# A hybrid encoder layer on eight cores: dense weights cast straight into their on-chip slots, and own token columns selected on chip

**Profile.** One profiled execution on the slowest core, in us unless ns is written; L12 is line 12 of the kernel. 1 busy time (PEld: TensorE's weight loads), 2 busy tenths in 40 slices (PEclk: granted clock), 3 DMA queues, 4 the chain that ended last, 5 costly groups with the idle time before them and its releaser, 6 DMA issues.

```text
span 2548.7 us, 39068 instructions; the slowest of 8 cores (2535.0 to 2548.7 us)
## 1 busy us (share of the span) xinstructions
PE 1891.8 (74%) x10676; PEld 859.0 (34%) x10676; DVE 1297.6 (51%) x2821; ACT 1427.3 (56%) x2296; POOL 230.3 (9%) x246
## 2 busy tenths in 40 slices
PE   4764444665888777878788777898878888866795
PEld 2431122333443332433333333333323333323342
DVE  0100014535455554467766755556474564565686
ACT  1200112322565665767877577889668798943462
POOL 1000000100000000001111100111010021110131
PEclk9977677777898876898999888999889999987897
DMA  9799976753242104411121421221141112142232
GB/s 165 128 160 143 156 136 127 115 97 76 50 79 49 27 15 152 110 52 52 67 69 47 143 101 29 73 70 67 59 160 48 55 65 79 65 145 83 83 133 92
DMA packets 59757, 230.78 MB, mean 91 GB/s; under 512 B 7248, under 2 KB 25248, under 8 KB 45216
## 3 DMA queue, kind: packets, MB, share of 16 engines
q0 software_dynamic: 19952, 104.19, 22.9%
q1 hardware_dynamic: 35248, 122.01, 14.0%
q10 hardware_dynamic: 4352, 2.10, 0.3%
HBM read 272.55 MB, written 51.25 MB: 127 GB/s over the span
## 4 chain that ended last, share of the span: by engine, by line
PE 43%; ACT 14%; DVE 13%; DMA 13%; issue 12%; another core or an unknown queue 3%; ACTq 1%; DVEq 1%; POOL 0%; SPq 0%; POOLq 0%
PE PS L864 9%; PE PS L479 6%; PE PS L962 5%; ACT ARENA L1147 4%; PE PS L856 4%; PE PS L823 3%; DMA ARENA<-ckt 3%; PE PS L807 3%; ACT ARENA L1143 3%; PE PS L827 2%; DMA ARENA<-xot 2%; PE PS L842 2%; DMA sgr<-ARENA 2%; DMA mk_o<-ARENA 2%
## 5 line engine op out<-in xcount | busy, mean ns | idle before, releaser
L864 PE MATMUL PS<-ARENA 128*128 128x512 bf16 (+1 forms) x2080 | 444.3, 367 | 48.0 <-DVE ARENA L1726 32.0
L1143 ACT ACTIVATE ARENA<-PS 128x1024 f32<-128x1024 f32 (+4 forms) x333 | 299.8, 900 | 201.1 <-PE PS L810 92.6
L1241 ACT ACTIVATE ARENA<-PS 128x1024 bf16<-128x1024 f32 (+3 forms) x320 | 287.5, 898 | 72.2 <-PE PS L827 65.4
L479 PE MATMUL PS<-ARENA 128*128 128x512 bf16 (+1 forms) x1096 | 275.2, 407 | 57.1 <-DMA ARENA<-w_v 32.7
L1147 ACT ACTIVATE ARENA<-ARENA 128x1024 bf16<-128x1024 f32 (+4 forms) x333 | 310.6, 933 | 1.3
L864 PEld LDWEIGHTS PS<-ARENA 128*128 128x128 bf16 x2080 | 190.1, 102 | 274.6 <-issue 107.1
L1626 DVE TENSOR_TENSOR ARENA<-ARENA 128x1024 bf16<-128x1024 bf16 (+3 forms) x288 | 174.3, 605 | 121.2 <-ACT ARENA L1147 86.7
L1900 POOL TENSOR_TENSOR ARENA<-ARENA 128x512 f32<-128x512 f32 (+1 forms) x88 | 147.4, 1675 | 717.3 <-DVE ARENA L1751 717.3
L807 PE MATMUL PS<-ARENA,KT 64*128 64x512 bf16 (+3 forms) x640 | 161.3, 371 | 58.6 <-ACT ARENA L1241 58.0
L962 PE MATMUL PS<-ARENA 128*128 128x512 bf16 (+1 forms) x748 | 182.2, 395 | 29.7 <-DVE ARENA L1762 29.6
L1302 ACT ACTIVATE ARENA<-PS,CONVP 128x512 f32<-128x512 f32 (+1 forms) x220 | 151.4, 699 | 87.3 <-PE PS L864 71.2
(11 more groups left out here) (189 smaller groups left out, 2254.3 us busy)
## 6 DMA issues: line engine op xcount, KB each, us to landing
ARENA<-w_up SPq DMA_DIRECT2D x40, 1024.0 KB, 5.0
ARENA<-xu POOLq DMA_DIRECT2D x16, 1024.0 KB, 13.3
ARENA<-w_dn SPq DMA_DIRECT2D x16, 1024.0 KB, 4.9
ARENA<-lnp POOLq DMA_DIRECT2D x24, 512.0 KB, 5.2
w_up<-w_up POOLq DMA_DIRECT2D x10, 1024.0 KB, 34.7
ARENA<-xot POOLq DMA_DIRECT2D x16, 512.0 KB, 8.7
ARENA<-w_o SPq DMA_DIRECT2D x8, 1024.0 KB, 5.8
ARENA<-w_q SPq DMA_DIRECT2D x8, 1024.0 KB, 5.8
```

The costliest lines, as they stand in the source:

```text
L479: ins = pe.matmul(PS[0:rows, b, :], xt(kc), wt[:, kc, :], start=kc == 0, stop=kc == 7)
L864: ins = pe.matmul(PS[:, b, 0:n], wslot(*wkey)[:, kc, fc * 128:(fc + 1) * 128], XT[:, kc, c0:c0 + n], start=kc == 0, stop=kc == 7)
L1143: act.activation(out=EXPZ_of(z, rows), in_=z, func=AF.Exp, scale=0.125).then_inc(*mark("expz", *key))
L1241: act.activation(out=ATT[it["x"]][:, :, it["q0"]:512], in_=z_of(it), func=AF.Exp, scale=0.125).then_inc(*read_mark("z", *it["job"]))
```

**Old kernel.**

| | us |
|---|---|
| median of 3 timed runs | 2634.7 |
| the three runs | 2577.54, 2634.7, 2665.75 |
| the profiled execution, device time | 2550.26 |
| its span, slowest core (the eight: 2535.0 to 2548.7) | 2548.7 |
| mean granted TensorE clock of that core | 0.861 |

**Computes.**

```python
def retention(q, k, v, s0, chunk):      # o_t = sum_{m<=t} gamma_h^(t-m) q_t k_m^T v_m (+ decayed state)
    ...
def stick_breaking_block(q, k, v, q_pos, k_pos):
    z = jnp.einsum('bhqd,bhkd->bhqk', q, k).astype(jnp.float32) * (SB_DH ** -0.5)
    valid = k_pos[None, :] < q_pos[:, None]
    log_fail = jnp.where(valid, jax.nn.log_sigmoid(-z), 0.0)
    after = lax.cumsum(log_fail, axis=3, reverse=True) - log_fail
    a = jnp.where(valid, jnp.exp(jax.nn.log_sigmoid(z) + after), 0.0)
    return jnp.einsum('bhqk,bhkd->bhqd', a, v.astype(jnp.float32)).astype(v.dtype)
...
def trunk_layer(x, mem_k, mem_v, ret_s0, sb_k_past, sb_v_past, conv_past, past_len, ...):
    rq, rk, rv, rg, sq, sk, sv = jnp.split(x @ w_in, IN_SPLITS, axis=-1)
    ...
    ro, ret_state = retention(rq, rk, rv, ret_s0, min(CHUNK, t))
    ro = ro * lax.rsqrt(jnp.mean(jnp.square(ro), -1, keepdims=True) + RMS_EPS)
    ro = merge_heads(ro.astype(x.dtype)) * jax.nn.silu(rg)
    ...
    so = merge_heads(stick_breaking_attention(sq, k_all, v_all, pos))
    mix = jnp.concatenate([ro, so], axis=-1) @ w_o
    x = layer_norm(DN_ALPHA * x + mix, ln1_g, ln1_b)
    x = layer_norm(DN_ALPHA * x + memory_attention(x, mem_k, mem_v, w_q_mem, w_o_mem), ln2_g, ln2_b)
    f, conv_state = conv_ffn(x, conv_past, w_up, conv_w, conv_b, w_down)   # (silu(a) * g) @ w_down
    x = layer_norm(DN_ALPHA * x + f, ln3_g, ln3_b)
    return x, sk, sv, ret_state.astype(ret_s0.dtype), conv_state
```

**Patch.** The separate conversions into HBM and the second load of them in the first dense part are gone. In that part GpSimd's queue loads each block from its float32 input, with the cast, straight into its `WS` slot; SyncE's queue then stores the slot to the scratch tensor, from which dense parts 1 to 3 load as before. GpSimd issues the load of block i+3 behind the unit that uses block i last, once that unit's matmuls are through and the store of block i has landed. The three slots now lie over the retention weights, so that the first three blocks are loaded ahead of the second fence, as soon as the last retention projections have read what they overwrite.

The `xot` input is gone too. VectorE makes `XO` from the two halves of `X8` with four operations of 128x1024 elements for a piece: the one half times `f`, then the other times `1-f` plus that (`f` is 0 or 1 for a core). The next load into that `X8` buffer waits for it. Smaller parts: the first weight and the first piece are loaded in halves, the constants `C16` later, the memory value weights one step earlier and the second of them over another block, and the memory keys and values are read back before the second fence.

```diff
@@ -202,15 +201,16 @@
     X8 = [pa([128, 8, 512], BF16) for _ in range(2)]
+    a_w3 = pa.at
+    WIN = {cb: pa([128, 8, 512], BF16) for cb in (1, 2, 0)}
     XO = pa([128, 8, 256], BF16)
     XMT, SGM = pa([128, 8, NM], BF16), pa([128, 512], BF16)
-    WIN = {cb: pa([128, 8, 512], BF16) for cb in (1, 2, 0)}
     a_own = pa.at
-    for cb in (3, 4, 5, 6):
+    for cb in (3, 6, 4, 5):
         WIN[cb] = pa([128, 8, 512], BF16)
     STGK, STGV = [pa([128, 2, 512], F32) for _ in range(2)], [pa([128, 4, 256], F32) for _ in range(2)]
     SGS, SQS = [pa([128, 512], BF16) for _ in range(2)], [pa([128, 4, 256], BF16) for _ in range(2)]
-    MW = {(0, 0): pa([128, 8, 512], BF16), (0, 1): pa([128, 8, 512], BF16), (1, 0): WIN[5], (1, 1): WIN[6]}
+    MW = {(0, 0): pa([128, 8, 512], BF16), (0, 1): pa([128, 8, 512], BF16), (1, 0): WIN[5], (1, 1): WIN[4]}
     MEMT, MKS, MVS = pa([128, 8, 256], BF16), pa([128, 8, 256], BF16), pa([128, 2, D], BF16)
@@ -238,22 +238,23 @@
     assert pa.at <= SB_AT
-    pa = Place(a_x8)
+    pa = Place(a_x8 + 8192)
     SRS, SR16 = pa([128, 2, 512], F32), pa([128, 2, 512], BF16)
     SCM = KBF[0][:, 0, 0:4 * NM].rearrange("p (h q) -> p h q", h=4)
 
     pb = Place(0)
     MKT, MV = pb([128, 8, 256], BF16), pb([128, 2, D], BF16)
+    XB, LNG = [pb([128, D], BF16) for i in range(2)], pb([128, D], F32)
+    assert pb.at == a_w3
+    WS = [pb([128, 8, 512], BF16) for _ in range(3)]
     BND = pb([128, 44, 32], F32)
     MIXR = pb([128, 4, 4, 128], BF16)
-    XB = [pb([128, D], BF16) for i in range(2)]
-    WS = [pb([128, 8, 512], BF16) for _ in range(3)]
     X = pb([128, 5, D], F32)
     XT = pb([128, 8, 608], BF16)
     d_h = pb.at
     HT = pb([128, HR, 576], BF16)
     QMT = piece(d_h, [128, 8, 608], BF16)
-    LNG, LNB = pb([128, D], F32), pb([128, D], F32)
+    LNB = pb([128, D], F32)
     OTM = pb([128, 8, NM], BF16)
@@ -303,11 +304,13 @@
         i = WI[key]
-        return after("%s%d" % ("w" if WL[i][5] else "wc", i % 3), i)
+        return after("%s%d" % ("w" if key[0] else "wc", i % 3), i)
 
@@ -383,6 +386,24 @@
 
+    def weight_of(u):
+
+        kind, a = u[0], u[1:]
+        if kind in ("wo", "om"):
+            return [WI[0, {"wo": "w_o", "om": "w_om"}[kind], a[1]]]
+        if kind in ("q", "qm"):
+            return [WI[0, "w_q", a[0] // 4]]
+        if kind in ("up", "upm"):
+            return [WI[0, a[1], a[0] // 4]]
+        if kind == "dn":
+            return [WI[0, "dn", a[1], a[0]]]
+        return [WI[0, "cache", i] for i in range(2)] if kind in ("ms", "mo") and a[0] == 4 else []
+
+    used_last = {i: u for _, u in dense_units(0) for i in weight_of(u)}
+    LAST_USE = {}
+    for i, u in sorted(used_last.items()):
+        LAST_USE.setdefault(u, []).append(i)
+
     def spread(work, tokens):
@@ -483,11 +504,15 @@
                 b = claim("a", "sk", u, i)
-                if i == 0:
+                if i == 0 and u == 0:
+                    pe.wait_ge(*after("win5h"))
+                    pe.wait_ge(*after("x8h"))
+                if i == 0 and u:
                     pe.wait_ge(*after("x8%d" % (u % 2), u))
-                    if u == 0:
+                for kc in range(8):
+                    if i == u == 0 and kc == 4:
                         pe.wait_ge(*after("win5"))
-                for kc in range(8):
+                        pe.wait_ge(*after("x80", 0))
                     ins = pe.matmul(PS[:, b, :], WIN[5][:, kc, i * 128:(i + 1) * 128], x8[:, kc, :], start=kc == 0, stop=kc == 7)
@@ -976,7 +1001,7 @@
 
-        return full(*w_last.get(i - 3, ("none",))) if i >= 3 else after("fence", "b")
+        return full(*w_last.get(i - 3, ("none",)))
 
@@ -1380,8 +1405,27 @@
 
+        def own_columns(n):
+
+            src = X8[n % 2][:, :, :].rearrange("p k (i a c) -> p k i a c", i=2, a=2)
+            dst = XO[:, :, :].rearrange("p k (i c) -> p k i c", i=2)
+            if n:
+                dve.wait_ge(*(full("g", 2 * n - 1) if n < 9 else full("q", 2 * (n - 9) + 1)))
+            dve.wait_ge(*after("x8%d" % (n % 2), n))
+            for i in range(2):
+                ins = dve.tensor_scalar(out=dst[:, :, i, :], in0=src[:, :, i, 1, :], scalar1=FO, scalar2=None, op0=ALU.mult)
+            ins.then_inc(*mark("xo_f", n))
+            dve.wait_ge(*after("xo_f", n))
+            for i in range(2):
+                ins = dve.scalar_tensor_tensor(out=dst[:, :, i, :], in0=src[:, :, i, 0, :], scalar=FS, in1=dst[:, :, i, :], op0=ALU.mult,
+                                               op1=ALU.add)
+            ins.then_inc(*mark("xo", n))
+
         def project_first(u):
             x = u % 2
+            if u == 0:
+                dve.wait_ge(*after("x8h"))
+                own_columns(0)
             for i in range(2):
@@ -1400,6 +1444,8 @@
                 copy(STGV[x][:, i, :], PS[:, bank("sv", u, i), 0:256], "sv", u, i)
+            if u < 7:
+                own_columns(u + 1)
 
@@ -1423,6 +1469,8 @@
         def project_second(u, j):
+            if j == 4:
+                own_columns(8 + u)
             if j >= 4:
@@ -1779,55 +1827,64 @@
                 pool.wait_ge(*after("pe_end", *(("p1", n - 2) if n < 10 else ("p2", n - 10))))
+                pool.wait_ge(*after("xo", n - 2))
             pool.dma_start(out=X8[n % 2][:, :, :], in_=xu[n % 8]).then_inc(*dma_mark("x8%d" % (n % 2), n))
 
-        def load_xo(n):
-            if n:
-                pool.wait_ge(*(full("g", 2 * n - 1) if n < 9 else full("q", 2 * (n - 9) + 1)))
-            pool.dma_start(out=XO[:, :, :], in_=xot[n % 8]).then_inc(*dma_mark("xo", n))
-
-        def convert(lo, hi):
-            for n, (key, (src, dst)) in enumerate(WB.items()):
-                if lo <= n < hi:
-                    pool.dma_start(out=dst, in_=src).then_inc(*dma_mark("cv%d" % (n // 4), n))
+        def load_weight(i):
+
+            key, nm, src, nk, ncols, wb = WL[i]
+            flat = WS[i % 3].rearrange("p k n -> p (k n)")
+            if nm == "cache":
+                n = key[2]
+                pool.dma_start(out=flat[:, 0:2048].rearrange("p (a b) -> p a b", a=8), in_=cmk[n]).then_inc(*dma_mark("wc%d" % (i % 3), i))
+                pool.dma_start(out=flat[:, 2048:4096].rearrange("p (a b) -> p a b", a=2), in_=cmv[n]).then_inc(*dma_mark("wc%d" % (i % 3), i))
+            else:
+                pool.dma_start(out=flat[:, 0:nk * ncols], in_=WB[wb][0]).then_inc(*dma_mark("wc%d" % (i % 3), i))
+
+        def next_weight(i):
+
+            if i < len(SLOT0):
+                pool.wait_ge(*w_free(i))
+                if WL[i - 3][1] != "cache":
+                    pool.wait_ge(*after("wb%d" % (i % 3), i - 3))
+                load_weight(i)
 
         def init():
-            load_win(5)
-            load_x8(0)
-            load_xo(0)
-            load_win(4)
-            pool.dma_start(out=C16[:, :], in_=cb16).then_inc(*dma_mark("c16"))
-            for cb in (3, 6):
+            for k0, k1, nm, x0 in ((0, 4, "win5h", "x8h"), (4, 8, "win5", "x80")):
+                pool.dma_start(out=WIN[5][:, k0:k1, :], in_=w_in[5, :, k0:k1, :]).then_inc(*dma_mark(nm))
+                pool.dma_start(out=X8[0][:, k0:k1, :], in_=xu[0, :, k0:k1, :]).then_inc(*(dma_mark(x0) if k0 == 0 else dma_mark(x0, 0)))
+            for cb in (4, 3, 6):
                 load_win(cb)
             load_x8(1)
             pool.dma_start(out=XMT[:, :, :], in_=xmt).then_inc(*dma_mark("xmt"))
 
         def project_first(u):
-            load_xo(u + 1)
             load_x8(u + 2)
             if u == 0:
                 pool.dma_start(out=MEMT[:, :, :], in_=memt).then_inc(*dma_mark("memt"))
+                pool.dma_start(out=C16[:, :], in_=cb16).then_inc(*dma_mark("c16"))
             if u in (1, 2):
                 pool.dma_start(out=MW[0, u - 1][:, :, :], in_=WD["w_k"][u - 1].rearrange("p (k n) -> p k n", k=8)).then_inc(*dma_mark("mw0%d" % (u - 1)))
             if u in (3, 4, 5):
                 load_win((1, 2, 0)[u - 3])
-            if u >= 1:
-                convert(2 * (u - 1), 2 * u)
-            if u == 7:
+            if u == 6:
                 for cbk in range(2):
-                    pool.wait_ge(*full(*(("sk", 7, 3), ("sv", 7, 3))[cbk]))
+                    pool.wait_ge(*full(*(("sk", 7, 3), ("sq", 7, 1))[cbk]))
                     pool.dma_start(out=MW[1, cbk][:, :, :], in_=WD["w_v"][cbk].rearrange("p (k n) -> p k n", k=8)).then_inc(*dma_mark("mw1%d" % cbk))
 
         def project_second(u, j):
-            if j == 7:
-                if u < 6:
-                    load_x8(u + 10)
-                if u < 5:
-                    convert(14 + 2 * u, 16 + 2 * u)
+            if j == 7 and u < 6:
+                load_x8(u + 10)
+            if j == 7 and u == 7:
+                pool.wait_ge(*full("rk", 7, 3))
+                load_weight(0)
+                pool.wait_ge(*after("pe_end", "p2", 7))
+                load_weight(1)
 
         def retention_step(u, j):
-            if j == 3 and u < 7:
-                load_xo(u + 9)
```

(40 more changed lines are left out.)

**After the run.** The kernel now needs 7.3% less time.

| | before | changed |
|---|---|---|
| median of the timed runs, us | 2606.12 (4 runs, 2553.38 to 2665.75) | 2376.12 (4 runs, 2372.25 to 2392.16) |
| ratio, with its 95% interval | | 0.9274 [0.9169, 0.9378] |
| span of the profiled execution, slowest core, us | 2548.7 | 2376.7 |
| mean granted TensorE clock of that core | 0.861 | 0.887 |

The changed kernel takes about 7% less. The two medians are further apart than the ratio, because in some runs of before one half of the chip was slower, and the ratio leaves those out. Of its own starting median, 2634.7 us, the forecast was 0.947 and its range 0.915 to 0.975, and the measured ratio of 0.927 lies inside.

A forecast was written before the change was run, and what follows sets the result against it. Up to about 400 us DMA was taken as the bound, then TensorE. Minus 110, minus 33, plus 8, plus 15 and minus 5 made minus 125 us: profiled 2550 to 2425 us, timed 2635 to about 2500; predicted 2495 us, 2410 to 2570.

The forecast's parts named there:

- minus 110: First part, 100 to 400 us: this stretch of 300 us was to shrink to about 190 us.
- 117 us for TensorE after 100 us: First part, 100 to 400 us: TensorE's 152 us of work at clock 0.74, rescaled to clock 0.96.
- stores, the last weights and the drain stay: First part, 100 to 400 us: reason for letting the stretch take about 190 us when TensorE's work needs 117.
- 7.4 us per MB: First 400 us: GpSimd's queue takes 314 us for 42.58 MB, used as the price of transfers removed.
- 136 us of queue time removed: First part: 14 MB of conversions and nine own-column loads of 0.5 MB, 18.5 MB, leave GpSimd's queue.
- The 8 us that the prediction charged VectorE: Second part: delay from VectorE's four added operations per piece, plus 8 us; in the first part it is nearly idle.
- minus 33 us for ten conversions gone: 400 to 550 us: TensorE's 84 busy us need 117 of 150 us at the next stretch's density.
- plus 15 us for casts that land late: First dense part: cast loads took 13.3 us, the old blocks 5.0 us, so some up-projection blocks come late.
- minus 5 for weights ready at the fence: First dense part: weights loaded ahead of the fence give back 5 us.
- five pairs of blocks at 3 us each: First dense part: with three slots, a pair's second up-projection block is needed two units after its slot frees.
- The strongest way to the other side: First dense part: blocked GpSimd delivers 24 blocks some 8 us late each, 190 us, ending at 2700 us; chance of slower 0.02.

**Why the prediction was right in direction and short in size.**

**The main cause.** In the first part, where the stream's pieces are projected, the kernel was bound by its DMA transfers, and the 14 weight conversions there were most of what bound it. With these 14 conversions alone put back into the changed kernel, its first part ended 130 us later (363.2 us instead of 232.9, means of eight cores) and its time rose from 2376 to 2504 us. The gain there, from 386.7 to 232.9 us, adds up from three steps: the own columns by VectorE alone bring the kernel before to 366.2 us, the changed kernel with the 14 conversions back stands at 363.2, so all else in the change that bears on this part (the first loads in halves, their new order, the memory value weights earlier) is worth about 3 us, and the conversions are the other 130. With all of the change but the selection of own columns the kernel took 0.931 of the time before, against 0.927 for all of it. The forecast said this: the engines' DMA share was 0.93 while TensorE was busy for half of the time, and TensorE's work would be the new floor. That is what happened: from 100 us to the end of the first part TensorE is now busy for 122 of 134 us.

**Where the 119 us are.** The forecast was 2495 us and the median 2376. For the profiled execution the forecast went from 2550 us to 2425, minus 125, and it took 2378, minus 172: 47 us are the mechanism's. The other 72 us are not. The timed median of before, 2635 us, stood 84 us above its profiled execution; the forecast kept 70 us of that distance, and the changed kernel's median stands 2 us below its own. The 47 us are nearly all in the first part, minus 154 (as a mean of the cores) instead of minus 110; the second part gave minus 30 for minus 25, and the dense parts plus 10 for plus 10.

**The step that failed** is what the first part would keep above TensorE's own work. The prediction worked out 117 us for TensorE after 100 us, and then let the stretch take 190 us, since "stores, the last weights and the drain stay": minus 110 us. Measured was minus 154 us. The 73 us of allowance were not in any row. The stores did not stay, because they were slow for the same reason as the loads. The gates' stores of 128 KB, on another queue, had landed in 26.7 us at the median and held ScalarE for 151 us, and through it TensorE for 73 us; in the changed kernel they landed in 6.6 us and held nobody, and with the conversions put back ScalarE waited 153 us for them again. The wait for the last weights, the memory value weights, 32.7 us, went for two reasons: the change also issues these loads earlier. With the conversions put back they landed late, up to 50.4 us, and TensorE did not wait for them, but for 28 us for VectorE's copies, which were held by small stores. So waits that named different releasers had one cause in the main.

**The 117 us were too low**, and this hid part of the error. They come from scaling TensorE's busy time by the mean clock, 152 us times 0.74 over 0.96. The clock did come out at 0.96, but the busy time did not follow it. The groups of matmuls show it, of before from 100 to 400 us and of the changed kernel from 100 to 234 us (number, busy us, mean ns of one, idle time before them):

```profile
L479 PE MATMUL PS<-ARENA 128*128 128x512 bf16 x339 | 80.2, 398 | 40.5 <-DMA ARENA<-w_v 32.7 <-DVE ARENA L1337 4.2 <-DVE ARENA L1349 3.5
L491 PE MATMUL PS<-ARENA 128*128 128x512 bf16 x160 | 44.6, 440 | 73.3 <-ACT ARENA L1046 73.3
L501 PE MATMUL PS<-ARENA 128*128 128x256 bf16 x160 | 23.1, 315 | 34.1 <-DMA ARENA<-xot 34.1
L532 PE MATMUL PS<-ARENA 128*128 128x256 bf16 x64 | 7.2, 273 | 0.0
```

```profile
L500 PE MATMUL PS<-ARENA 128*128 128x512 bf16 x285 | 66.1, 391 | 11.4 <-DVE ARENA L1362 11.0
L516 PE MATMUL PS<-ARENA 128*128 128x512 bf16 x147 | 33.2, 379 | 0.2
L526 PE MATMUL PS<-ARENA 128*128 128x256 bf16 x160 | 18.3, 273 | 0.0
L557 PE MATMUL PS<-ARENA 128*128 128x256 bf16 x64 | 7.1, 272 | 0.0
```

Only the second and third group became clearly faster, 44.6 us for 160 against 33.2 for 147, and 23.1 against 18.3 for 160. These are the two behind the repeated waits for ScalarE and for the own columns (73.3 and 34.1 us). The largest took 398 ns for a matmul before and 391 after, although the mean clock of the stretch rose from 0.74 to 0.96. At the busy time per matmul of the changed kernel the 723 of before need about 140 us and not 117. So the stretch, 190 us by the forecast and about 146 by the measured gain, kept some 6 us above TensorE's work and not 73. So the mean clock of this stretch, with its long waits in it, was not the clock of most of its matmuls.

**The price per MB was low.** The queue's mean of 7.4 us per MB was used for all that went away. With the conversions put back alone they cost 9.2 us of the engines' time per MB written, the loads that stayed 6.3. The 9.2 is an upper value: it puts all added time down to the conversions, and beside 14 plain copies on the other queue the same loads took 164.7 us instead of 146.5. If they did so beside the conversions too, these cost 8 us per MB, still more than 7.4. The forecast had 136 us of queue time removed; by the two traces GpSimd's queue went from 313.6 us (79.8% of 393) to 146.5 us, so 167 us. A part of that gap is a unit: the forecast counted blocks of 1024 KB as 1 MB, and its 18.5 are 19.4 of the page's MB, 143 us. A mean over cheap and dear transfers undervalues the removal of the dear ones. The nearer estimate counts bytes at HBM: a cast load reads 2 MB for each MB that it writes on chip, a conversion moves 3, a plain copy of the same block 4. Putting back 14 conversions (44.0 MB at HBM) lengthened the first part by 130 us, and 14 plain copies (58.7 MB) by 166: 3.0 and 2.8 us per MB. So the bytes account for nearly all of the price and leave little for the cast; whether HBM or the DMA engines' writing side is the narrow place, the runs do not separate.

**One queue or all engines.** The prediction argued with GpSimd's queue. It is the wrong unit, though it gave the right sign: 14 plain copies on SyncE's queue lengthened the first part by 159 us, on GpSimd's by 166 us. The Trainium skill, "DMA: Bandwidth & Descriptors", section "Issuing engines are not separate DMA queues", says that DMAs from ScalarE, SyncE and GpSimd run on the same 16 engines and interleave. The runs agree, with these 159 and 166 us, and with the gates' store of 128 KB on SyncE's queue held up by conversions on GpSimd's.

**Own columns on VectorE.** Alone, this part gave 24 us in the mean of the cores (2543.0 to 2519.5; ratio 0.9895 [0.9805, 0.9986]); on top of the rest it gave 6 us (2374.6 to 2368.7), which the timed ratios do not separate from nothing. With the columns loaded TensorE was already busy for 130 of the last 148 us of the first part, so the two gains do not add. The 8 us that the prediction charged VectorE for it in the second part do not show: that part took 532.5 us with the selection and 530.3 us with the loads in the changed kernel, 558.2 and 562.8 us in the kernel before.

**Second part.** Forecast were minus 33 us for ten conversions gone. With the weights' part of the change alone it was minus 32.5 us (562.8 to 530.3). The size agrees with the way it was found, the density of a neighbouring stretch with a low DMA share. No run put these ten conversions back alone, and that part also has the first three weight loads in it, so how much of the agreement is luck stays open.

**First dense part.** Forecast was plus 15 us for casts that land late, minus 5 for weights ready at the fence. Measured was plus 9 us for this part, 477.6 to 486.7 us as means of the cores, and nothing behind it. That the sum came out is in part luck. Before, no core's TensorE waited for a weight load in this part, so ready weights had nothing to give back, and the way was another than five pairs of blocks at 3 us each. In this part, from 806 us on, TensorE waited 5.1 us for one output block of the memory attention and 3.1 us for one up-projection block:

```profile
PE PS L881 <- DMA ARENA<-w_om: 5.1, 1, 5.1
...
PE PS L889 <- DMA ARENA<-w_up: 3.1, 1, 3.1
```

Over the eight cores these two waits come to 3 to 9 us, 6 as a mean; what the other 3 us are stays open. The cast loads of the up-projection landed in 10.8 us at the median, not 13.3, and no wait for others of them is listed. The strongest way to the other side, 8 us late for each of 24 blocks, did not come near.

**Clock.** The granted clock in the first part rose from a mean of 0.79 to 0.97 as TensorE no longer stood idle for DMA. The prediction took the 0.96 that a busy stretch showed, and for the clock itself that was fair:

```profile
0.00:393.00 393.00, 216.34 (x1094) 111.21 (x1095) 43.86 (x83) 53.71 (x96) 24.99 (x51) 0.79 0.91 148
```

```profile
0.00:233.00 233.00, 195.78 (x1071) 104.24 (x1088) 69.02 (x115) 56.19 (x96) 14.98 (x30) 0.97 0.81 166
```

The first row is of before, the second of the changed kernel, both over their whole first part. The same work has 216 us of matmul time at the lower mean clock and 196 us at the higher (1094 and 1071 recorded matmuls). Scaling 216 us by the two clocks would give 176.

**What to carry to other kernels.**

Where the DMA share is near 0.9, TensorE stands for half of the time and several engines wait for different things, small stores on other queues among them, suspect one cause: follow each releaser to its DMA, and expect most of these waits to go when the volume goes, down to the floor of the next engine. The share alone does not tell: with the conversions moved out of the first part it was still 0.89 there, and the part took 249 us instead of 387. Take that floor group by group, from matmuls that stand behind no long wait, and not from busy time scaled by the mean clock: that gave 117 us for what needs about 140. Price what is removed by its own bytes read and written, not by its queue's mean: here a conversion from HBM to HBM cost 8 to 9.2 us of the engines' time per MB written and a cast load 6.3. And a conversion need not vanish to be worth moving: with all 24 kept but none of them in the first part the kernel already took 0.964 of the time before, though in the second part small loads then landed late beside them.

**What the hardware showed beside this.**

A plain float32 copy of a weight block (2 MB read, 2 MB written) from HBM to HBM was dearer than its cast to half the bytes: 14 of them cost 166 us against 130. The 96 KB loads on SyncE's queue, 3.1 us at the median, took up to 60.5 us beside conversions on GpSimd's queue, and with that VectorE stood for 98 us on one core. In that run the second part ended between 782 and 877 us on different cores. The four cores that ended it last had waited 90 to 98 us for these loads, the others 13 to 43 us; why the loads were so much later on those four stays open.
